# First norm of a three-part layer stack: rounding the input ahead of its squares, and summing the squares by token on TensorE inside the second weight tile

### What does this kernel compute?

```python
def rmsnorm(x, g):
    xf = x.astype(F32)
    y = xf * lax.rsqrt(jnp.mean(xf * xf, axis=-1, keepdims=True) + RMS_EPS)
    return (y * g.astype(F32)).astype(x.dtype)

def s5_layer(h, g_pre, ...):
    xn = rmsnorm(h, g_pre)
    uz = xn @ w_in
    u, z = jnp.split(uz, 2, axis=-1)
    y = s5_ssm(u, a_re, a_im, log_dt, b_re, b_im, c_re, c_im, d_skip)
    ...
```

### What was edited?

ACT rounds all 16 blocks of the input without squares in between, and squares them afterwards into nine buffers of `wk`. The additions on DVE are gone: PE multiplies each 128x128 piece of the squares, as the stationary operand, by a column of ones, and so sums by token into four columns (64 products, in four groups of 16, between the blocks of tile 1). The root and the reciprocal are taken on 128x4 (tokens on partitions); `norm_diagonal` puts the result on four diagonals, one product with ones spreads it over all partitions (behind block 9 of tile 1), and ACT copies it to `rstd`. Tiles 0 and 1 wait for the low part of the weights by quarter. On DVE the first `z_scale` stands in `parameters` at the place of the second, and the second a little later; on ACT the rounding of tile 2's weights stands ahead of the root. The remaining edits only renumber semaphore values.

```diff
-        def make_lo(pool, n, slot, part=slice(None)):
+        def make_lo(pool, n, slot, part=slice(None), by_quarter=False):
             pool.wait_ge(w_hi, n + 1)
             for c in pieces(n)[part]:
                 ins = pool.tensor_tensor(wlo[:, slot, c], wraw[:, slot, c], whi[:, slot, c].bitcast(F32), ALU.subtract)
+                if by_quarter and c.stop < D:
+                    ins.then_inc(w_lp, 1)
...
             link(d.tensor_tensor(den, p_ar2, t1, ALU.add))
             link(d.reciprocal(den, den))
+            norm_diagonal(d, link, 0)
             link(d.tensor_scalar(pr3[:, :, 0], ones[:, 0:SG], sgn, None, ALU.mult))
...
             link(d.tensor_tensor(m["m8"], m["m8"], m["m8"], ALU.mult))
-            z_scale(d, 1, 1, 1)
+            d.wait_ge(n0, 2)
+            z_scale(d, 0, 0, 0)
...
             link(d.tensor_scalar(abi[:, g_], abi[:, g_], sgn, None, ALU.mult))
+            z_scale(d, 1, 1, 1)
...
-        sqb0 = [banks[5], banks[6]]
+        sq0 = [wk[:, 2176 + i * T:2176 + (i + 1) * T] for i in range(4)] + \
+            [wk[:, 6656 + i * T:6656 + (i + 1) * T] for i in range(5)]
+        n0 = sem("n0")
+
+        def first_squares(act):
+            for k in range(KT):
+                if k >= 9:
+                    act.wait_ge(ssq, 4 * ((k - 9) // 4 + 1))
+                act.activation(sq0[k % 9], g1[:, k * T:(k + 1) * T], ACT.Square).then_inc(sq_f, 1)
+
+        def first_sum(pe, q):
+            pe.wait_ge(sq_f, 4 * q + 4)
+            for k in range(4 * q, 4 * q + 4):
+                for b in range(4):
+                    ins = pe.matmul(ps_st[:, b:b + 1], sq0[k % 9][:, b * P:(b + 1) * P], ones[:, 0:1],
+                                    start=(k == 0 and b == 0), stop=(k == KT - 1 and b == 3))
+            ins.then_inc(ssq, 4)
+            return ins
+
+        def first_spread(pe):
+            pe.wait_ge(st_rd, 1)
+            pe.matmul(banks[6], ones[:, :], ssum[:, :], start=True, stop=True).then_inc(n0, 1)
+
+        def first_root(act):
+            act.wait_ge(ssq, 16)
+            act.activation(rstd[:, 0:4], ps_st[:, 0:4], ACT.Sqrt, bias=vec[:, V_EPS6:V_EPS6 + 1], scale=1.0 / D)\
+               .then_inc(st_sd, 1)
+            act.wait_ge(n0, 1)
+            act.activation(rstd[:, :], banks[6], ACT.Copy).then_inc(n0, 1)
...
             for n in range(EARLY + 1):
-                make_lo(pool, n, n % 2)
+                make_lo(pool, n, n % 2, by_quarter=n < 2)
...
-            split_hi(act, g1, V_G1, 0, (sqb0, 0), landed=(x_part, 16), ks=range(13, KT))
+            split_hi(act, g1, V_G1, 0, landed=(x_part, 16), ks=range(13, KT))
+            first_squares(act)
             act.wait_ge(pa_th, 1)
             link(act.activation(pre["v9"], p_th, ACT.Sin))
             act.activation(pre["v8"], p_abs, ACT.Sin, bias=vec[:, V_HPI:V_HPI + 1], scale=-1.0).then_inc(pa_sc, 1)
-            norm_root(act, V_EPS6, st_mm, 1)
-            for n in range(EARLY - 1):
+            act.wait_ge(gemm, 1)
+            make_hi(act, 2, 0, slot_order(0, 1))
+            first_root(act)
+            z_silu(act, 0)
+            for n in range(1, EARLY - 1):
                 act.wait_ge(gemm, n + 1)
                 make_hi(act, n + 2, n % 2, slot_order(n % 2, n // 2 + 1))
                 z_silu(act, n)
...
-            split_lo(d, g1, V_G1, 0, (sqb0, 0))
+            split_lo(d, g1, V_G1, 0)
             angle(d, link)
             exp_by_hand(d, link, p_am, p_x, p_n, p_f)
-            norm_recip(d, link, 0)
-            z_scale(d, 0, 0, 0)
             parameters(d, link)
...
-            project(pe, 0, 0, wait_r=0)
-            norm_sum(pe, 0)
-            for n in range(1, EARLY):
+            project(pe, 0, 0, wait_r=0, parts=0)
+            for q in range(4):
+                first_sum(pe, q)
+                project(pe, 1, 1, range(2 * q, 2 * q + 2), parts=3)
+            project(pe, 1, 1, range(8, 10), parts=3)
+            first_spread(pe)
+            project(pe, 1, 1, range(10, KT), parts=3)
+            for n in range(2, EARLY):
                 project(pe, n, n % 2)
```

More of the change, by code:

```diff
@@ L1359, in fox_first @@
             n = N_GATE + 1
-            project(pe, n, 1, range(0, 12), held=N_GATE, parts=0)
+            project(pe, n, 1, range(0, 12), held=N_GATE, parts=LP_GATE)
             norm_sum(pe, 2)
-            project(pe, n, 1, range(12, KT), parts=0)
+            project(pe, n, 1, range(12, KT), parts=LP_GATE)
             project(pe, n + 1, 0, to=banks[6], held=N_GATE)
@@ L2412, in _ @@
             act.activation(rstd[:, 0:1], vec[:, V_ONE:V_ONE + 1], ACT.Square)
-            split_hi(act, g1, V_G1, 0, (sqb0, 0), landed=(x_part, 16), ks=range(0, 2))
+            split_hi(act, g1, V_G1, 0, landed=(x_part, 16), ks=range(0, 2))
             make_hi(act, 0, 0, slot_order(0, 0))
-            split_hi(act, g1, V_G1, 0, (sqb0, 0), landed=(x_part, 16), ks=range(2, 13))
+            split_hi(act, g1, V_G1, 0, landed=(x_part, 16), ks=range(2, 13))
             make_hi(act, 1, 1, slot_order(1, 0))
-            split_hi(act, g1, V_G1, 0, (sqb0, 0), landed=(x_part, 16), ks=range(13, KT))
+            split_hi(act, g1, V_G1, 0, landed=(x_part, 16), ks=range(13, KT))
+            first_squares(act)
             act.wait_ge(pa_th, 1)
@@ L2450, in _ @@
             act_out(act, 63, 1, 31, 15, V_GPOST0, 16, True, scaled=1)
-            norm_root_by_token(act, V_EPS6, 2)
+            norm_root_by_token(act, V_EPS6, 1)
             act.wait_ge(gemm, N_KV0)
@@ L2457, in _ @@
             squares(act, 32, range(EARLY_SQ, KT))
-            norm_root(act, V_EPS6, st_mm, 4)
+            norm_root(act, V_EPS6, st_mm, 3)
             gate_act(act)
@@ L2480, in _ @@
             act_out(act, N_LORA - 1, 0, (N_LORA - 1) // 2, 15, V_GPOST1, 48, False)
-            norm_root_by_token(act, V_EPS6, 5)
+            norm_root_by_token(act, V_EPS6, 4)
             act.wait_ge(gemm, N_LORA)
@@ L2489, in _ @@
             make_hi(act, N_LORA + 4, 1, (N_LORA + 4) // 2)
-            norm_root(act, V_EPS5, st_mm, 7)
+            norm_root(act, V_EPS5, st_mm, 6)
             for i in range(3):
@@ L2520, in _ @@
             act_last(act, N_W2 + 15, 1, N_W2 // 2 + 7, 15, more=False)
-            norm_root_by_token(act, V_EPS5, 8)
+            norm_root_by_token(act, V_EPS5, 7)
         @block.vector
@@ L2552, in _ @@
             d.wait_ge(x_in, 64)
-            residual_and_split(d, N_KV0, 0, None, 48, 3)
+            residual_and_split(d, N_KV0, 0, None, 48, 2)
             add_squares(d, 32, 16)
@@ L2573, in _ @@
             norm_diagonal(d, link, 3)
-            residual_and_split(d, N_LORA, 16, V_G2, 80, 6)
+            residual_and_split(d, N_LORA, 16, V_G2, 80, 5)
             add_squares(d, 64, 32)
@@ L2604, in _ @@
             norm_diagonal(d, link, 5)
-            d.wait_ge(st_mm, 9)
+            d.wait_ge(st_mm, 8)
             for k in range(KT):
@@ L2671 @@
 K_DVE = 4
-LP_FO, LP_LORA, LP_LAST = 3, 6, 9
+LP_GATE, LP_FO, LP_LORA, LP_LAST = 6, 9, 12, 15
 LAG = 3
```

### Where does the old version spend its time?

How to read it: one execution, slowest core, us unless ns; L and a number is a source line. 1 busy time by engine, 2 the same in 40 slices (tenths; PEclk the granted TensorE clock), 3 DMA queues, 4 the chain that set the end, 5 groups by cost and what they waited for, 6 DMA issues and landing times.

```text
span 3092.2 us, 53339 instructions
## 1 busy us (share of the span) xinstructions
PE 3001.3 (97%) x21200; PEld 2376.6 (77%) x21200; DVE 1320.5 (43%) x2128; ACT 1159.0 (37%) x1581; POOL 1629.0 (53%) x1351
## 2 busy tenths in 40 slices
PE   7899999999899999999999989999999999998997
PEld 5778788888678888888888867777777777775686
DVE  8788861120443222231331046346345355355712
ACT  5455653243543232332343253243243243234521
POOL 4455544454667777777764454443443444344252
PEclk9999999999899999999999999999999999998999
DMA  4566773242222222222222242222222222224522
GB/s 170 178 197 193 207 201 143 95 151 95 70 91 100 85 88 98 89 88 85 92 95 82 96 157 98 76 98 86 83 92 75 87 100 77 90 75 140 168 107 95
DMA packets 128903, 347.32 MB, mean 112 GB/s; under 512 B 61920, under 2 KB 64992, under 8 KB 98288
## 3 DMA queue, kind: packets, MB, share of 16 engines
q1 hardware_dynamic: 128752, 345.08, 33.5%
HBM read 305.41 MB, written 34.90 MB: 110 GB/s over the span
## 4 chain that ended last, share of the span: by engine, by line
PE 76%; issue 9%; POOL 8%; DVE 4%; ACT 2%; DMA 1%; SPq 0%; POOLq 0%; DVEq 0%; ACTq 0%
PE bank L192 22%; PE bank L194 21%; PE bank L193 21%; POOL wlo L169 6%; PE bank L1406 1%; PE bank L1388 1%; PE bank L1744 1%; PE bank L1755 1%; PE bank L2057 1%; POOL wk L640 1%; PE bank L1397 1%; PE bank L1723 0%; PE bank L2131 0%; PE bank L2097 0%; DMA wraw<-in_wall_dram 0%
## 5 line engine op out<-in xcount | busy, mean ns | idle before, releaser
L169 POOL TENSOR_TENSOR wlo<-wraw,whi 128x512 fp32r<-128x512 f32 (+1 forms) x896 | 1175.3, 1342 | 1217.2 <-ACT whi L164 1217.1
L192 PE MATMUL bank<-rhi,whi 128*128 128x512 f32 x3632 | 1470.2, 405 | 45.7 <-POOL wlo L169 27.0
L194 PE MATMUL bank<-rhi,wlo 128*128 128x512 f32 x3632 | 1420.6, 391 | 0.0
L193 PE MATMUL bank<-rlo,whi 128*128 128x512 f32 x3632 | 1420.2, 391 | 0.0
L192 PEld LDWEIGHTS bank<-rhi,whi 128*128 128x128 f32 x3632 | 684.3, 188 | 227.4 <-issue 51.1
L194 PEld LDWEIGHTS bank<-rhi,wlo 128*128 128x128 f32 x3632 | 684.5, 188 | 146.0
L193 PEld LDWEIGHTS bank<-rlo,whi 128*128 128x128 f32 x3632 | 685.2, 189 | 142.9 <-issue 11.8
L164 ACT ACTIVATE whi<-wraw 128x2048 fp32r<-128x2048 f32 (+2 forms) x227 | 428.1, 1886 | 483.2 <-PE bank L194 305.1
L1180 POOL TENSOR_TENSOR wraw<-wraw,vec 128x512 f32<-128x512 f32 x248 | 252.1, 1047 | 0.0
L957 DVE TENSOR_TENSOR ssum<-ssum,wk 128x512 f32<-128x512 f32 x28 | 20.6, 737 | 278.1 <-ACT wk L947 278.1
L947 ACT ACTIVATE wk<-bank 128x512 f32<-128x512 f32 x32 | 27.8, 870 | 218.0 <-PE bank L194 218.0
(11 more groups left out here) (378 smaller groups left out, 2981.3 us busy)
## 6 DMA issues: line engine op xcount, KB each, us to landing
wraw<-in_wall_dram SPq DMA_DIRECT2D x223, 1024.0 KB, 4.9
g<-in_bmat_dram SPq DMA_DIRECT2D x16, 512.0 KB, 3.9
g<-scr_e SPq DMA_DIRECT2D x128, 64.0 KB, 3.2
scr_a<-ssum SPq DMA_DIRECT2D x24, 256.0 KB, 2.1
g<-in_xp_dram SPq DMA_DIRECT2D x4, 1024.0 KB, 10.7
g<-in_cmat_dram SPq DMA_DIRECT2D x16, 256.0 KB, 7.2
scr_u<-wk SPq DMA_DIRECT2D x16, 256.0 KB, 2.7
scr_y<-wk SPq DMA_DIRECT2D x16, 256.0 KB, 3.1
```

Of the source, the lines that this page charges most:

```text
L169: ins = pool.tensor_tensor(wlo[:, slot, c], wraw[:, slot, c], whi[:, slot, c].bitcast(F32), ALU.subtract)
L192: pe.matmul(out[:, :], whk, rhi[:, k, :], start=(k == first), stop=False)
L193: pe.matmul(out[:, :], whk, rlo[:, k, :], start=False, stop=False)
L194: ins = pe.matmul(out[:, :], wlk, rhi[:, k, :], start=False, stop=(k == last))
```

### How fast was the old version?

| | |
|---|---|
| median of 3 runs | 3095.05 us (3089.12 to 3098.42) |
| profiled execution: own time, and span | 3093.94 us, span 3092.2 us |
| busy share of the span | PE 97%, PEld 77%, POOL 53%, DVE 43%, ACT 37% |
| mean granted clock of PE | 0.988 |
| chain that ended last | PE 76%, issue 9%, POOL 8%, DVE 4%, ACT 2% |
| one ACT rounding of a 128x512 block, one square | 0.71 us, 0.58 to 0.60 us |
| one DVE low part of a block: alone, with POOL at work | 0.74 us, 1.15 to 1.32 us |
| one DVE addition to the sum of squares | 0.67 us |

### What was expected?

PE and DVE run close together at the start, and the steps need both. Tile 0's 7 us gain, the added products, powers at most 2 us later and 2 to 3 us of clock net about 1 us won: 3094 us, range 3084 to 3106.

### Did it help?

Run time stayed within half a per cent, up by 0.38%.

The changed kernel takes 3107.74 us (median of 6 runs, 3101.37 to 3113.45) against 3095.77 us before (6 runs, 3089.12 to 3098.42). The ratio is 1.0038, with a 95% interval of 1.0028 to 1.0048: slower by 12.0 us. The profiled execution took 3107.84 us, with a span of 3106.1 us.

What follows compares the result with a forecast made beforehand.

Steps and rivals of the forecast that it cites:

- the 64 products and the second weight tile: PE, tile 1: 64 one-column products take 13 to 15 us; tile 1 ends near 54 us, tile 2 starts 6 us later.
- strongest way to slower: PE's clock falls among one-column products, tile 1 ends 8 to 12 us later still, about 3106 us; chance of slower 0.20.
- The work of the new products at the full clock: PE: four one-column products are 8 records in 0.95 us, so 64 are 128 records, some 13 to 15 us.
- The end of the first tile: PE, tile 0: earlier start and input blocks at 0.7 to 1.2 us end it near 28 us, 7 us won.
- The first step's scaling: DVE waits for sums near 46 us, then PE's projection near 86 us; powers come at most 2 us later.
- The idle time further on: PE arrives 6 us later at the product that had idled 4.90 us, and the idle time closes.
- the clock behind it: PE's clock of 0.56 behind the idle product should stay up, giving back 2 to 3 us.

### Why was the prediction wrong?

**The main cause: PE's clock fell among the one-column products that sum the squares.** From 36.7 to 63.9 us, 27 us, PE ran at half the clock for all but some 3.6 us; in this stretch lay three of the four groups of sums and half of the second weight tile. With 128 columns in place of one, and number, order and place of the products kept, the clock stayed up and the kernel took 3096.93 us in place of 3107.74: 10.8 us less, or 9.5 of the 12.0 us lost, each run taken against the kernel before in its own set of runs.

**The failed step: the 64 products and the second weight tile were priced at the full clock, 14 and 11 us.** From the end of the first tile to the start of the third, with the spread, the prediction had 14 + 1 + 11 = 26 us; the changed kernel took 37.4 us (32.48 to 69.90), and the four groups alone 21.2 us (3.63, 6.83, 6.82 and 3.87). The prediction had named the fall as its strongest way to slower, 8 to 12 us on the second tile and about 3106 us in all; against the run with 128 columns the tile's end moved by 11.2 us, and the time was 3107.74 us. It knew the mechanism and took it for the less likely case.

The price came from four one-column products of a later norm, 0.95 us in the trace of before. They stood behind a long run of full products: the granted clock from 760 to 809 us was 1.00. That was a price for four, not for four groups of sixteen. In the changed kernel the clock fell without idle time: PE was busy for 8.00 us of 8.00 us from 37 to 45 us, at a clock of 0.50. The Trainium skill's "TensorE: Matmul & The Clock Gate" says, in Part 1 under "What's actually happening", that the clock gate follows how busy PE has recently been, and under "HAM oscillation — how this bites in real kernels" it tells of falls after idle time. This fall is not one of the second kind, and the busy time of the records did not announce it; what the gate goes by beyond that, no run here shows.

**The work of the new products at the full clock: right.** Thirteen to fifteen us were forecast for the 64 products. With 128 columns, at a clock of 1.00, the four groups took 15.0 us (3.73 us and three times 3.74 us), and from the end of the first tile to the start of the third 26.2 us passed, for the 26 us forecast.

**The end of the first tile: 28 us forecast, 32.48 us measured.** The prediction let DVE make the input's low parts at 0.7 to 1.2 us a block once the additions were gone. While POOL works on the weights' low parts, a block costs 1.7 us. Before the change, for two blocks, each with its addition:

```profile
31.49 1.18 DVE L803 SCALAR_TENSOR_TENSOR rlo<-g,vec,rhi 128x512 fp32r<-128x512 f32 x1
32.59 0.67 DVE L815 TENSOR_TENSOR ssum<-ssum,bank 128x512 f32<-128x512 f32 x1
33.19 1.17 DVE L803 SCALAR_TENSOR_TENSOR rlo<-g,vec,rhi 128x512 fp32r<-128x512 f32 x1
```

and after it, without additions, beside POOL:

```profile
25.76 3.46 DVE L808 SCALAR_TENSOR_TENSOR rlo<-g,vec,rhi 128x512 fp32r<-128x512 f32 x2
27.45 3.47 DVE L808 SCALAR_TENSOR_TENSOR rlo<-g,vec,rhi 128x512 fp32r<-128x512 f32 x2
...
25.25 3.42 POOL L169 TENSOR_TENSOR wlo<-wraw,whi 128x512 fp32r<-128x512 f32 x2
26.93 3.44 POOL L169 TENSOR_TENSOR wlo<-wraw,whi 128x512 fp32r<-128x512 f32 x2
```

The blocks follow each other by 1.70 us both times (31.49 to 33.19 before; two in 27.45 - 25.76 = 1.69 us steps after), in step with POOL's pieces, 1.68 us apart. The chain of work that ended last runs through these low parts from 17.42 to 30.93 us. The additions had run in time that DVE could not use for low parts. So the early start won 2.7 us at the end of the first tile (35.22 to 32.48 us), where 7 us were forecast. That DVE waits for POOL there is read from the equal pace; it was not tried alone. This second miss alone did not decide the outcome: it is still in the run with 128 columns, which took 3096.93 us.

**The first step's scaling: late through PE first, with DVE close behind.** DVE was to wait for the root until near 46 us and the state-space powers to come at most 2 us late, with PE ending the first step's projection near 86 us. DVE waited 19.42 us for the root and went on at 61.46 us, and the scaling of the first step came 17.1 us late, at 102.74 us. But the wait that ended last there was for PE's product, 2.19 us; DVE itself was there 14.9 us late. Before the change that projection had lain ready: ScalarE (ACT), which waited for the same tile's end, went on at 80.31 us, and DVE, busy with the powers, came to the scaling at 85.67 us, 5.4 us later.

```profile
80.31 1.92 ACT L164 ACTIVATE whi<-wraw 128x2048 fp32r<-128x2048 f32 x1 [0.41 <-PE bank L194]
```

This slack takes the 22.6 us by which the third tile starts late down to 17.1 us at the scaling. With 128 columns DVE's wait for the root was 9.9 us, the third tile started 11.3 us late and the scaling came 5.8 us late, again behind a last wait for PE, of 2.20 us. So the full clock alone did not keep the powers within 2 us: the third tile was to start 6 us late, and the end of the first tile, 32.48 us in place of 28, accounts for most of the rest.

**The idle time further on: it closed, as forecast; the clock behind it came back in part.** PE's wait of 4.90 us for the product of the second step is gone, and from the first step's scaling to the last step's the delay goes from 17.1 to 13.4 us (399.9 to 413.3 us). The prediction also had the clock, 0.56 from 110 to 120 us before, stay up there, worth 2 to 3 us. It was 1.00 in that stretch, but 0.83 in the one ahead, where PE waited 2.04 us for POOL's low part of the weights:

```profile
100.00:110.00 10.00, 7.96 (x28) 6.10 (x28) 7.48 (x8) 1.91 (x1) 9.92 (x11) 0.83 0.39 119
110.00:120.00 10.00, 10.00 (x59) 7.85 (x57) 1.15 (x3) 5.12 (x10) 3.62 (x3) 1.00 0.72 213
...
104.74 0.55 PE L194 MATMUL bank<-rhi,whi 128*128 128x512 f32 x1 [2.04 <-POOL wlo L169]
```

Nine full products ran at the lower level there, against twelve before, 0.43 us apart in place of 0.23, and the 16 small products of the second step took 0.63 in place of 1.06 us. By these rows about 1 us came back, an estimate.

**The rest of the change gains.** With only a quarter of the sums left (the squares of 12 of 16 blocks left out of them), and everything else in place, the kernel took 3088.25 us, 6.2 us less than the 3094.45 us before. So the rest of the change is worth about that much when PE is not filled with sums; which part of it, the earlier start, the rounding ahead or the small root, was not tried.

### What carries over to other kernels?

Groups of products with one moving column can cost PE's clock as well as their own time: price a long run of them at both levels, and look at the granted clock where the profile has some. Groups of 16 lost it here and groups of four, with the same six full products between, kept it. Where the stationary operand changes for each product anyway, more columns can be nearly free (128 were, here), and they can keep the clock up. Work taken off an engine gains only what that engine could use: see first what paces its other instructions. And ask of each late instruction which of its waits ends last: a long wait earlier on its engine need not be what makes it late.

### What did the runs show of the hardware?

- A busy PE can lose its clock: at 32.48 us it began 16 one-column products, at 36.74 us it ran at the lower level, and from 36.8 to 56.7 us it was busy throughout at a granted clock of 0.50. Groups of four such products, with the same six full products between them, left the clock at 1.00.
- A product of a 128x128 float32 stationary operand with 128 columns took about as long as with one: 32 records in 3.73 us against 3.63 us, both at the full clock.
- DVE's low parts (two input blocks and the output in SBUF) kept POOL's pace of 1.7 us a piece while both worked, against 0.74 us for one alone.
